# Down projection in seven products of matrix halves

**Profile.** The page is one execution under the profiler, slowest core; times in us unless marked ns, Lnnn a source line. Parts: engine busy times, 40 slices in busy tenths (PEclk is TensorE's granted clock), DMA queues, the critical chain, the costliest instruction groups (busy, mean ns, idle before and its releaser), DMA issues.

```text
span 2161.0 us, 33158 instructions; the slowest of 8 cores (2150.5 to 2161.0 us)
## 1 busy us (share of the span) xinstructions
PE 2097.6 (97%) x11282; PEld 1028.1 (48%) x11282; DVE 1054.7 (49%) x1825; ACT 726.8 (34%) x1276; POOL 338.0 (16%) x299
## 2 busy tenths in 40 slices
PE   6999999999999999999999999999999999999997
PEld 3455555444444444444445555544444444444443
DVE  1225777443645445454232377755346454554533
ACT  2545654222331322223124465532223213222220
POOL 2000000000034124041220000000003140422402
PEclk9999999999999999999999999999999999999998
DMA  9865345676672553627931021155114517255241
GB/s 138 158 70 79 56 64 136 131 137 89 112 257 84 187 179 119 232 78 232 176 104 20 11 51 37 35 147 157 20 20 151 195 74 269 92 185 186 107 173 72
DMA packets 63781, 260.49 MB, mean 121 GB/s; under 512 B 9626, under 2 KB 9778, under 8 KB 52028
## 3 DMA queue, kind: packets, MB, share of 16 engines
q1 hardware_dynamic: 45268, 197.29, 26.5%
q0 software_dynamic: 18352, 61.09, 19.6%
HBM read 299.98 MB, written 38.28 MB: 157 GB/s over the span
## 4 chain that ended last, share of the span: by engine, by line
PE 90%; DVE 3%; DMA 3%; issue 2%; ACT 1%; POOL 1%; DVEq 0%; SPq 0%; POOLq 0%; ACTq 0%
PE bank L566 19%; PE bank L571 19%; PE bank L355 16%; PE bank L500 9%; PE bank L343 8%; PE bank L522 5%; PE bank L538 5%; PE bank L439 3%; PE bank L415 2%; PE bank L469 1%; DMA rbc<-rden_s 1%; PE bank L551 1%; DMA xs<-x 1%; DVE st L1023 1%; DVE st L1032 1%
## 5 line engine op out<-in xcount | busy, mean ns | idle before, releaser
L571 PE MATMUL bank<-wdn,hidT 128*128 128x512 bf16 x2048 | 448.4, 379 | 0.9 <-ACT xT L648 0.9
L566 PE MATMUL bank<-h1T,wup 128*128 128x512 bf16 x2048 | 443.8, 379 | 3.7 <-DMA wup<-wup_s 2.6
L355 PE MATMUL bank<-xT,wqk 128*128 128x512 bf16 x1536 | 355.9, 380 | 0.5 <-ACT V L648 0.2
L566 PEld LDWEIGHTS bank<-h1T,wup 128*128 128x128 bf16 x2048 | 200.1, 98 | 246.4 <-issue 6.1
L571 PEld LDWEIGHTS bank<-wdn,hidT 128*128 128x128 bf16 x2048 | 200.1, 98 | 235.7 <-issue 1.1
L1096 DVE TENSOR_SCALAR rr<-bank,pvec 128x512 f32<-128x512 f32 x256 | 190.5, 750 | 221.6 <-PE bank L566 218.6
L805 ACT ACTIVATE hidT<-rr 128x512 bf16<-128x512 f32 x256 | 161.4, 631 | 259.5 <-DVE rr L1096 259.1
L500 PE MATMUL bank<-xT,wg 128*128 128x512 bf16 x1024 | 231.1, 379 | 0.0
L355 PEld LDWEIGHTS bank<-xT,wqk 128*128 128x128 bf16 x1536 | 141.4, 98 | 174.0 <-issue 16.9
L895 DVE TENSOR_TENSOR acc<-bank,acc 65x512 f32<-65x512 f32 (+2 forms) x154 | 129.0, 872 | 129.5 <-PE bank L439 128.8
L731 ACT ACTIVATE PT<-bank 128x448 bf16<-128x448 f32 (+1 forms) x320 | 165.3, 569 | 35.7 <-PE bank L415 27.8
(11 more groups left out here) (96 smaller groups left out, 1767.9 us busy)
## 6 DMA issues: line engine op xcount, KB each, us to landing
wup<-wup_s SPq DMA_DIRECT2D x128, 512.0 KB, 5.2
wdn<-wdn_s SPq DMA_DIRECT2D x64, 1024.0 KB, 6.1
row<-x SPq DMA_DIRECT2D x32, 512.0 KB, 6.9
out<-row SPq DMA_DIRECT2D x32, 512.0 KB, 2.6
wqk<-wqk POOLq DMA_DIRECT2D x24, 512.0 KB, 7.0
xs<-x POOLq DMA_DIRECT2D x32, 256.0 KB, 7.7
wup_s<-wup POOLq DMA_DIRECT2D x8, 1024.0 KB, 17.4
rbc<-rden_s SPq DMA_DIRECT2D x32, 256.0 KB, 5.2
```

The source lines that it names most:

```text
L355: ins = pe.matmul(bk[:, :], wqk[:, k % 2, which, dc, :], xT[s][:, dc, cs512(tq)], start=dc == 0, stop=dc == 7)
L566: ins = pe.matmul(bk[:, :], wup[:, n % 4, dc, (j % 2) * 128:(j % 2 + 1) * 128], h1T[:, dc, :], start=dc == 0, stop=dc == 7)
L571: return pe.matmul(bk[:, :], hidT[:, fc, sub * 128:(sub + 1) * 128], wdn[s][(8 * tq + 4 * half + fc // 8) % 5][:, fc % 8, :], start=fc == ...
```

**Starting point.**

| | before |
|---|---|
| median of 3 runs | 2161.37 us (2160.53 to 2164.99) |
| profiled execution | 2162.55 us, span 2161.0 us |
| TensorE matmul busy | 2097.6 us (97%), 11282 matmuls |
| VectorE busy | 1054.7 us (49%) |
| ScalarE busy | 726.8 us (34%) |
| GpSimd busy | 338.0 us (16%) |
| chain that ended last | PE 90%; DVE 3%; DMA 3%; issue 2%; ACT 1%; POOL 1% |
| DMA moved | 260.49 MB, mean 121 GB/s |
| granted clock, mean of the eight cores | 0.994 to 0.997 |

**Computes.**

```python
D_MODEL = 1024; BATCH = 16; SEQ = 2048; D_FF = 4 * D_MODEL

def _sq_relu_mlp(x, w_up, b_up, w_down, b_down):
    h = jnp.square(jax.nn.relu(jnp.einsum('bsd,df->bsf', x, w_up) + b_up))
    return jnp.einsum('bsf,fd->bsd', h, w_down) + b_down

def reference(...):
    h = x
    for layer in range(DEPTH):
        mix = _token_mixing(h, ...)
        h = _layer_norm(DEEPNORM_ALPHA * h + mix, ln1_g[layer], ln1_b[layer])
        ff = _sq_relu_mlp(h, w_up[layer], b_up[layer], w_down[layer], b_down[layer])
        h = _layer_norm(DEEPNORM_ALPHA * h + ff, ln2_g[layer], ln2_b[layer])
    return h
```

**Modification.** A quarter's down projection is a product of a 512 x 4096 and a 4096 x 1024 matrix. Both are cut into halves each way, and the four output quarters (256 tokens x 512 outputs) are made from seven products of 32 matmuls, each with an epilogue for its two token blocks, by Strassen's scheme in the variant with shared sums. Of the seven right sides five are sums or differences of quarters of `w_down`; VectorE makes them once, in 160 operations on 128 x 256 f32 tiles spread over attention blocks 0 to 9 of the first sequence, from blocks that GpSimd's DMA loads through two buffers and stores with pieces of 256 bf16. Of the left sides five are sums of quarters of `hidT`, made by VectorE in each quarter (one operation of 16 x 256 per partition each). ScalarE takes the first product out, VectorE adds the second, and GpSimd adds the sum to two output quarters (`spread`). The ring of `wdn` now has ten buffers of 512 KB, 28 loads per quarter. `sumw` takes the place of `wfc`, which is saved in DRAM and read back for the second sequence. Second-layer normalisation of three of four token blocks moves behind the first up tiles of the next quarter, and six of the next sequence's sixteen input transposes move behind the down projection.

```diff
+NWDN = 10
...
+COMB_STEPS = [(k, i) for k in range(10) for i in range(steps_of(k)) if (k, i) > (0, 1)
+              for _ in range(4 if steps_of(k) == 4 else 2)]
+COMB_STEPS += [(10, 0)] * (160 - len(COMB_STEPS))
...
-    wdn_s = nc.dram_tensor("wdn_s", [8, 128, 8 * 512], BF16).ap()
+    wdn_s = nc.dram_tensor("wdn_s", [28, 128, 4 * 512], BF16).ap()
+    wfc_s = nc.dram_tensor("wfc_s", [128, 8 * 516], BF16).ap()
...
-    wdn = [[at("wdn%d%d" % (s, i), (50624, 58816, 134592, HERE[s], HERE[s] + 8192)[i], BF16, [8, 512])
-            for i in range(5)] for s in range(NSEQ)]
+    wdn = [[at("wdn%d%d" % (s, i), (50624, HERE[s], 134592)[i // 4] + 4096 * (i % 4), BF16, [4, 512])
+            for i in range(NWDN)] for s in range(NSEQ)]
...
+    e12 = at("e12", 150976, F32, [2, 512])
+    sumh = at("sumh", 91584, BF16, [16, 256])
+    sumw = at("sumw", 1088, BF16, [16, 256])
+    sumr = at("sumr", 142784, BF16, [16, 256])
+    blk = [at("blk%d" % i, 9632 + 4096 * i, F32, [4, 256]) for i in range(2)]
+    comb = [at("comb%d" % i, (208736, 177408)[i], BF16, [5, 256]) for i in range(2)]
...
+    DOWN = ((0, 0, False, "A"), (2, 1, False, "B"), (4, 2, False, "D"), (0, 6, True, "E"), (2, 5, True, "F"),
+            (4, 3, True, "G"), (0, 4, False, "H"))
+
+    def used(s, n):
+        tq, p, h = n // 28, n % 28 // 4, n % 4
+        return (s, tq, p, 1) if h == 3 else (s, n, "chunk")
...
-        def down(s, tq, half, sub, fc, bk):
-            return pe.matmul(bk[:, :], hidT[:, fc, sub * 128:(sub + 1) * 128],
-                             wdn[s][(8 * tq + 4 * half + fc // 8) % 5][:, fc % 8, :], start=fc == 0, stop=fc == 31)
+        def down(s, tq, p):
+
+            b0, _, goes_on, reader = DOWN[p]
+            left = (hidT[:, 0:16, 0:256], hidT[:, 16:32, 256:512], sumr if tq == 3 else sumh, hidT[:, 0:16, 0:256],
+                    sumw, hidT[:, 16:32, 0:256], hidT[:, 0:16, 256:512])[p]
+            until = a_e if reader == "A" else d_res
+            bks = [take(("down", s, tq, p, i), (until, (s, tq, reader, i)), b0 + i) for i in range(2)]
+            if p >= 2:
+                pe.wait_ge(d_sum.sem, d_sum.at((s, tq, p)))
+
+            def run(i, h):
+                n = 28 * tq + 4 * p + h
+                for c in range(4 * h, 4 * h + 4):
+                    if p < 2 and i == 0:
+                        pe.wait_ge(a_sq.sem, a_sq.at((s, tq, 16 * p + c)))
+                    ins = pe.matmul(bks[i][:, :], left[:, c, i * 128:(i + 1) * 128], wdn[s][n % NWDN][:, c % 4, :],
+                                    start=c == 0 and not goes_on, stop=c == 15, skip_group_check=True)
+                if h == 3:
+                    ins.then_inc(down_mm.sem, down_mm.tick((s, tq, p, i)))
+                elif i == 1:
+                    ins.then_inc(down_mm.sem, down_mm.tick((s, n, "chunk")))
+
+            for k in range(8):
+                i, h = (k // 4, k % 4) if p == 6 else (k % 2, k // 2)
+                n = 28 * tq + 4 * p + h
+                if i == 0:
+                    pe.wait_ge(wdn_in[n % NWDN].sem, wdn_in[n % NWDN].at((s, n)))
+                run(i, h)
+                if k in (3, 7):
+                    yield
 
         def mlp(s):
             for sub in range(4):
                 turn_h(s, sub)
             pe.wait_ge(d_y.sem, d_y.at((s, 7, 3, "m")))
-            mix(s, 4, 6)
+            mix(s, 4, 0)
             for tq in range(4):
                 up(s, tq)
+                t0 = 4 * tq + 4
                 if 0 < tq < 3:
-                    mix(s, 4 * tq + 4, 4)
-
-                bks = [take(("down", s, tq, 0, sub), (d_res, (s, tq, 0, sub)), sub) for sub in range(4)]
-                for g in range(4):
-                    n = 8 * tq + g
-                    pe.wait_ge(wdn_in[n % 5].sem, wdn_in[n % 5].at((s, n)))
-                    for sub in range(4):
-                        for fc in range(8 * g, 8 * g + 8):
-                            if sub == 0:
-                                pe.wait_ge(a_sq.sem, a_sq.at((s, tq, fc)))
-                            ins = down(s, tq, 0, sub, fc, bks[sub])
-                        if g == 3:
-                            ins.then_inc(down_mm.sem, down_mm.tick((s, tq, 0, sub)))
-                    if g < 3:
-                        ins.then_inc(down_mm.sem, down_mm.tick((s, n, "chunk")))
-                    if tq < 3:
-                        if g < 3:
-                            mix(s, 4 * tq + 5 + g, 4)
-                        turn_h(s, 4 * tq + 4 + g, 6)
-                    elif s + 1 < NSEQ:
-                        x_tile(s + 1, 2 * g, 4)
-                        x_tile(s + 1, 2 * g + 1, 5)
-
-                for sub in range(4):
-                    bk = take(("down", s, tq, 1, sub), (d_res, (s, tq, 1, sub)), 4 + sub)
-                    for fc in range(32):
-                        n = 8 * tq + 4 + fc // 8
-                        if sub == 0 and fc % 8 == 0:
-                            pe.wait_ge(wdn_in[n % 5].sem, wdn_in[n % 5].at((s, n)))
-                        ins = down(s, tq, 1, sub, fc, bk)
-                        if sub == 3 and fc % 8 == 7 and fc < 31:
-                            ins.then_inc(down_mm.sem, down_mm.tick((s, n, "chunk")))
-                    ins.then_inc(down_mm.sem, down_mm.tick((s, tq, 1, sub)))
-                    if tq == 3 and s + 1 < NSEQ:
-                        x_tile(s + 1, 8 + 2 * sub, sub % 2)
-                        x_tile(s + 1, 9 + 2 * sub, 2 + sub % 2)
+                    mix(s, t0, 6)
+                for p in range(7):
+                    for h, _ in enumerate(down(s, tq, p)):
+                        if tq == 3 and s + 1 < NSEQ:
+                            if p >= 2:
+                                x_tile(s + 1, 2 * p + h - 4, 6 + h)
+                        elif tq < 3 and h == 0 and p == 3:
+                            mix(s, t0 + 3, 6)
+                        elif tq < 3 and h == 1 and p < 2:
+                            mix(s, t0 + 1 + p, 6)
+                        elif tq < 3 and h == 1 and p < 6:
+                            turn_h(s, t0 + p - 2, 6)
...
+                    if c < 6:
+                        x_tile(s, 10 + c)
...
+        def first_out(s, tq, i):
+            act.wait_ge(a_sq.sem, a_sq.at((s, tq, 31)))
+            act.wait_ge(down_mm.sem, down_mm.at((s, tq, 0, i)))
+            copy(e12[:, i, :], bank[place["down", s, tq, 0, i]][:, :], a_e, (s, tq, "A", i))
...
+        def combine_blocks(c, n):
+
+            a, b, op = ((1, 3, ALU.subtract), (2, 0, ALU.subtract), (0, 3, ALU.add), (2, 3, ALU.add), (0, 1, ALU.add))[n]
+            if n == 0:
+                dve.wait_ge(blk_in[c % 2].sem, blk_in[c % 2].at(c))
+                if c >= 2:
+                    dve.wait_ge(comb_out[c % 2].sem, comb_out[c % 2].at(c - 2))
+            dve.tensor_tensor(out=comb[c % 2][:, n, :], in0=blk[c % 2][:, a, :], in1=blk[c % 2][:, b, :],
+                              op=op).then_inc(d_comb.sem, d_comb.tick((c, n)))
...
+                if s == 0:
+                    for m, at_step in enumerate(COMB_STEPS):
+                        if at_step == (k, i):
+                            combine_blocks(m // 5, m % 5)
...
+        def left_sum(s, tq, p):
+
+            q = {(h, t): hidT[:, 16 * h:16 * h + 16, 256 * t:256 * t + 256] for h in range(2) for t in range(2)}
+            out, a, b, op = {2: (sumr if tq == 3 else sumh, q[0, 0], q[1, 1], ALU.add),
+                             4: (sumw, q[0, 1], q[1, 1], ALU.add),
+                             6: (q[0, 1], q[0, 1], q[0, 0], ALU.subtract),
+                             3: (q[0, 0], q[0, 0], q[1, 0], ALU.add),
+                             5: (q[1, 0], q[1, 0], q[1, 1], ALU.subtract)}[p]
+            if p == 2:
+                dve.wait_ge(a_sq.sem, a_sq.at((s, tq, 31)))
+                if tq == 3:
+                    for r in range(2):
+                        dve.wait_ge(out_done[r].sem, out_done[r].at((s, 8 + r)))
+            if p == 4 and s == 0 and tq == 0:
+                dve.wait_ge(wfc_out_s.sem, wfc_out_s.at(0))
+            if p == 6:
+                dve.wait_ge(d_sum.sem, d_sum.at((s, tq, 4)))
+            if p == 3:
+                dve.wait_ge(d_sum.sem, d_sum.at((s, tq, 6)))
+                dve.wait_ge(down_mm.sem, down_mm.at((s, tq, 0, 1)))
+            if p == 5:
+                dve.wait_ge(d_sum.sem, d_sum.at((s, tq, 3)))
+            dve.tensor_tensor(out=out, in0=a, in1=b, op=op).then_inc(d_sum.sem, d_sum.tick((s, tq, p)))
+
+        def quarter(s, tq, t, n, i):
+            return row[s][(4 * tq + 2 * t + i) % NROW][:, n * 512:(n + 1) * 512]
+
+        def second_out(s, tq, i):
+            dve.wait_ge(down_mm.sem, down_mm.at((s, tq, 1, i)))
+            dve.wait_ge(a_e.sem, a_e.at((s, tq, "A", i)))
+            dve.tensor_tensor(out=e12[:, i, :], in0=bank[place["down", s, tq, 1, i]][:, :], in1=e12[:, i, :],
+                              op=ALU.add).then_inc(d_res.sem, d_res.tick((s, tq, "B", i)))
+
```

(247 more changed lines are left out.)

35 lines of the change are left out of this document (24 added, 11 removed).

**Forecast.** The prediction took TensorE to bound the kernel (chain 90% PE). From 2161 us it took 56 for fewer matmuls and added 22 for the first attention and 8 for the MLP and end: 2135 us, range 2106 to 2170 us.

**After the run.** The edit cost 3.6% of the run time.

The changed kernel takes 2238.94 us, median of 4 runs (2234.57 to 2244.48); the kernel before took 2161.95 us beside it. The ratio is 1.0356, with a 95% interval of 1.0334 to 1.0377: 77 us slower. The forecast was 2135 us. In some executions of any of these kernels the cores of one die show a lower granted clock and the time is longer; the ratios, the profiles and the one time given for the transfers alone rest on the others.

The account below looks back on a forecast made before the run.

Parts of the forecast that it names:

- The gain, forecast as 56 us by 256 matmuls fewer: MLP down projection: seven products in place of eight leave out 256 matmuls at 0.219 us, 56 us, all on the path.
- its 8 us for the MLP: Price for possibly late weight loads, the order of the input transposes and the longer epilogue at the end: 8 us.
- its other fear: MLP: weight traffic of a quarter rises from 8 MB to 14 MB; loads may come late in the first sequence's last quarter.
- VectorE's sums, forecast as 67 us that fill it: First attention: 160 weight sums of 0.42 us, 67 us of VectorE, leave it full or slightly over.
- the windows of 36 to 39 busy us in 50: First attention before the change: VectorE already busy 36 to 39 of 50 us, taken as leaving little room for sums.
- The left sums: MLP: sums of 4096 bf16 columns at 2.4 us, five in a quarter, 12 us, mostly hidden under 14 us of products.
- one 22 us for a full VectorE and for the sums' wait on GpSimd's DMA queue: First attention: late bank releases by VectorE and sums waiting for loads queued with weight casts, together 22 us.
- The forecast's rival: VectorE and DMA queue stall first attention at every cast, low clock, 50 us; 20 us in MLP; 2175 us; slower 0.18.
- 20 us of late weights in the MLP: MLP: the part of the rival's sum for late weight chunks, 20 us.
- a lower clock: First attention: part of the 22 us was to come as a lower TensorE clock, as 0.93 in one window showed.

**Why the prediction was wrong.**

**Main cause.** The change put 96 block transfers into GpSimd's DMA queue, all but two of them in the first attention, where that queue moved 47.8 MB in place of 16.5. VectorE and GpSimd's own program wait for them to land. With the sums kept, but all these transfers except two loads and the waits for them left out, the kernel took 2126.1 us, 37 us faster than before; with them it took 2238.9 us. The first attention took 300.7 us before, 303.6 us with the sums alone, 359.8 us with the loads added and 420.2 us with the stores too. GpSimd's transfers took 129 us of the 16 engines' time in that stretch before, and 280 us after.

**The gain, forecast as 56 us by 256 matmuls fewer: right in mechanism, 46 us reached the end.** Busy time of the down projection fell by 50.9 us in the records, since a matmul took 0.222 us in place of 0.219, and the two MLPs gave 46.0 us. The tail took 6.3 us: from the last matmul's end it is 21.3 us now (2216.2 to 2237.5) against 15.0 us (2146.0 to 2161.0), because the last products finish the four token blocks close together, and VectorE normalises them one after the other. The forecast had this in its 8 us for the MLP, and the 14 MB of weights per quarter, its other fear, cost next to nothing: TensorE waited 0.4 us for `wdn` in the whole run.

**VectorE's sums, forecast as 67 us that fill it: the duration was right, the consequence wrong.** One takes 416 ns where 420 was estimated, and 60.3 us in all. But the windows of 36 to 39 busy us in 50 left room: with the sums alone VectorE was busy 224 of 304 us and attention grew by 2.9 us. VectorE at 74% busy, with the sums placed behind the next step's multiplication, did not bound this stretch. The left sums were 2.29 us where 2.4 was estimated, and they hid.

**The step that failed: one 22 us for a full VectorE and for the sums' wait on GpSimd's DMA queue.** "I price both at 22 us" named the queue of the sums' loads, gave it no time of its own, and left out the two stores of every block. The waits on that queue, with the slower clock that came with them, were nearly the whole loss in the first attention: 119.5 us in place of 22, of which the sums by themselves make 2.9. What was missing was a reckoning of the landings that somebody waits for. The kernel before shows the durations: a 512 KB load through GpSimd lands in 7 us, a weight cast in 17.4 us. In the changed kernel the load and the two stores of a block land in 5.0, 7.1 and 8.0 us, 20 us together, through two buffers, while attention has, by my estimate, some 6 us for a block in its later part (20 us for 3.2 blocks). Landings overlap, so their sum is no limit by itself: counts times medians give, as an estimate, some 850 us for the block transfers, the 1 MB casts and the projection weights in these 420 us.

The forecast's rival (VectorE and the queue stall attention at every weight cast, low clock, 50 us) had the right mechanism for the loads. With the stores left out the first attention took 56 us longer than with the sums alone, and VectorE waited 51.8 us, 47.5 of it in three waits for loads issued soon after casts. The rival had no stores in it, so it had under half of the loss, and its chance was too small. That the kernel without the stores took 2175.3 us, the rival's 2175, is luck: that sum had 20 us of late weights in the MLP, which did not come.

**How the time gets to TensorE.** VectorE's program has the sums ahead of attention's additions, so it waited 116.7 us for blocks, and TensorE waited 95.4 us for the banks that those additions empty. The other 29 us are slower matmuls: the granted clock was 0.74 in the window from 200 to 250 us, where TensorE was busy 22.81 of 50 us, and 0.88 over the stretch. That part the forecast had as "a lower clock" without a size. VectorE's place in this chain is not the source. With 150 of 160 sums and VectorE's waits out, the transfers alone still took the kernel to 2218.35 us, now by 77.4 us of waiting for projection weights, which GpSimd issues in the same program after waiting 217.6 us for stores to land. With the next block's load freed from waiting for a store, and the unsummed quarters copied from DRAM to DRAM, it was 2278.2 us: the wait moved to the store of the sums.

**What the loss is made of, as far as shown.** The loads, 56 us (47 of them idle time of TensorE, chiefly behind weight casts, and 9 slower matmuls); the stores, 60 us, and 30 us of the whole went when the sums' store was one piece of 2560 bytes per partition in place of five of 512 (the pieces of the other store then lay side by side too). The seven weight casts in the same stretch are in both: moved into the merge, in the kernel with the freed load, they gave 62 us of the first attention, and 393.3 us were left. These don't add up to one account, since each changes what the others queue behind. The Trainium skill's page "DMA: Bandwidth & Descriptors" puts line rate at pieces of 512 bytes and more (Specifications); here pieces of exactly 512 bytes landed in 8.0 us and the same bytes in pieces of 2560 in 4.1 us, so for this store the measurement decides against reading that as enough. The same page (Anatomy of one DMA) says that a wait stands at the issuing sequencer and that the DMA engines only drain their queues; the trace agrees, with GpSimd's sequencer held 183.0 us in all ahead of its block loads, 122.2 of them until a store had landed.

Open: whether what is left without the casts is the queue's capacity or the wait for landings with only two buffers. GpSimd's queue took 67% of the engines' time in the changed kernel's first attention, 51% with the loads alone and 65% with the casts moved, so it was not full on average, though all queues together kept the engines 95% busy in the 30 us behind two casts in the kernel without the stores. No run with all the transfers had more buffers, or was free of both GpSimd's and VectorE's waits. Also open: whether the block traffic would be harmless on SyncE's queue, and how much of a cast's 17 us is the conversion. None of these was tried.

**What to carry to other kernels.**

Work moved "under" another stage brings its transfers along: before counting the work as hidden, list the landings that some program waits for, the stores among them and the long transfers issued just ahead of them, against the time that the stage has for each round. Operand preparation that waits for a DMA must not stand ahead of the critical engine's releases in an in-order program; but changing which wait comes first can just move the wait, as here, where taking something out of the queue (the stores, the casts) or storing longer pieces shortened the stage each time. Idle share of a compute engine says nothing of the transfers that feed it.

**What the runs showed of the hardware that had not been expected.**

A store of 320 KB from SBUF to DRAM through GpSimd's queue landed in a median of 8.0 us in 640 pieces of 512 bytes, and in 4.1 us in 128 pieces of 2560 bytes; its issue took 896 and 575 ns. A store of 128 KB that converts f32 to bf16 landed in 7.1 us, longer than a 512 KB load (5.0 us), and in 39.8 us when issued right behind casts of 1 MB and 2 MB and a 512 KB load. A 512 KB load, 4.8 us in the median without the stores, took 27.3 us some 12 us behind such a pair of casts. In the window from 200 to 250 us of the changed kernel the 16 DMA engines were 81% busy at 125 GB/s; in the MLP, with plain loads, 85% busy moved 293 GB/s. And 160 VectorE operations of 0.42 us between the steps of an attention in which it was 58% busy (173.15 of 300.70 us) cost 2.9 us.
